# The block inverse of a chunked scan on compact 64x64 blocks, and attention in eight half units

**Trace summary.** The page is one execution under the profiler, slowest core; times in us unless marked ns, Lnnn a source line. Parts: engine busy times, 40 slices in busy tenths (PEclk is TensorE's granted clock), DMA queues, the critical chain, the costliest instruction groups (busy, mean ns, idle before and its releaser), DMA issues.

```text
span 3189.0 us, 40529 instructions
## 1 busy us (share of the span) xinstructions
PE 2982.5 (94%) x16544; PEld 2369.8 (74%) x16544; DVE 1621.7 (51%) x2512; ACT 1076.0 (34%) x1649; POOL 19.6 (1%) x57
## 2 busy tenths in 40 slices
PE   8789999878999979999999998899999999987998
PEld 7568876756887758888345997588877888665898
DVE  1644478164547853333697775633336333313654
ACT  1433277243336742121305232422214222212433
POOL 0000000000000000000000000000000000000000
PEclk9999999999999989999999999999999999998999
DMA  6457688455678932232212002322222222120452
GB/s 256 195 200 290 258 338 341 169 212 206 256 275 321 355 141 92 93 105 79 106 67 93 1 1 106 119 94 104 92 79 93 92 98 100 53 79 14 158 182 96
DMA packets 69102, 479.25 MB, mean 150 GB/s; under 512 B 7377, under 2 KB 10833, under 8 KB 11729
## 3 DMA queue, kind: packets, MB, share of 16 engines
q1 hardware_dynamic: 67616, 473.16, 40.0%
q10 hardware_dynamic: 1328, 3.90, 0.3%
HBM read 475.98 MB, written 1.05 MB: 150 GB/s over the span
## 4 chain that ended last, share of the span: by engine, by line
PE 77%; DVE 6%; PEld 6%; ACT 5%; issue 2%; DMA 2%; PEldq 2%; DVEq 0%; ACTq 0%; SPq 0%
PE ps L610 19%; PE ps L611 19%; PE ps L612 19%; PE ps L602 7%; PEld ps L602 5%; PE ps L2191 2%; PE ps L1892 1%; PE ps L1601 1%; PE ps L2234 1%; PE ps L916 1%; PE ps L1616 1%; PE ps L1979 1%; ACT w_hi L623 1%; PE ps L2233 1%; DMA ring<-in_moe_up 1%
## 5 line engine op out<-in xcount | busy, mean ns | idle before, releaser
L631 DVE TENSOR_TENSOR w_lo<-ring,w_hi 128x1024 fp32r<-128x1024 f32 x560 | 680.0, 1223 | 699.0 <-ACT w_hi L623 693.5
L623 ACT ACTIVATE w_hi<-ring 128x1024 fp32r<-128x1024 f32 x560 | 590.8, 1059 | 902.2 <-PE ps L612 751.8
L610 PE MATMUL ps<-x_hi,w_hi 128*128 128x512 f32 (+1 forms) x1472 | 539.1, 366 | 23.5 <-DVE x_lo L1038 12.0
L612 PE MATMUL ps<-x_hi,w_lo 128*128 128x512 f32 (+1 forms) x1472 | 537.9, 365 | 0.0
L611 PE MATMUL ps<-x_lo,w_hi 128*128 128x512 f32 (+1 forms) x1472 | 537.8, 365 | 0.0
L610 PEld LDWEIGHTS ps<-x_hi,w_hi 128*128 128x128 f32 x1472 | 279.9, 190 | 71.5 <-issue 24.2
L612 PEld LDWEIGHTS ps<-x_hi,w_lo 128*128 128x128 f32 x1472 | 279.5, 190 | 44.1
L611 PEld LDWEIGHTS ps<-x_lo,w_hi 128*128 128x128 f32 x1472 | 279.8, 190 | 43.6
L602 PE MATMUL ps<-HM,ring 128*128 128x256 f32 (+1 forms) x864 | 266.8, 471 | 9.6 <-ACT HM L1027 6.3
L610 PE MATMUL ps<-h_hi,w_hi 128*128 128x512 f32 (+1 forms) x704 | 255.2, 362 | 0.0
L611 PE MATMUL ps<-h_lo,w_hi 128*128 128x512 f32 (+1 forms) x704 | 255.2, 362 | 0.0
(11 more groups left out here) (409 smaller groups left out, 4244.9 us busy)
## 6 DMA issues: line engine op xcount, KB each, us to landing
ring<-in_moe_up SPq DMA_DIRECT2D x128, 1024.0 KB, 5.3
ring<-in_ff_up SPq DMA_DIRECT2D x88, 1024.0 KB, 4.8
ring<-in_ada SPq DMA_DIRECT2D x72, 1024.0 KB, 5.4
ring<-in_moe_down SPq DMA_DIRECT2D x64, 1024.0 KB, 5.4
ring<-in_ff_down SPq DMA_DIRECT2D x44, 1024.0 KB, 4.7
ring<-in_w_in SPq DMA_DIRECT2D x14, 1024.0 KB, 7.4
ring<-in_even_in SPq DMA_DIRECT2D x10, 1024.0 KB, 4.8
ring<-in_w_o SPq DMA_DIRECT2D x8, 1024.0 KB, 7.3
```

What stands on the lines that cost most here:

```text
L610: pe.matmul(dst, hi, xh, start=start, stop=False, skip_group_check=True)
L612: return pe.matmul(dst, lo, xh, start=False, stop=stop, skip_group_check=True)
L623: act.activation(w_hi[:, j % HALVES, :], ring[:, u % SLOTS, (j % 2) * D:(j % 2 + 1) * D], ACT.Copy)\
L631: dve.tensor_tensor(w_lo[:, j % HALVES, :], ring[:, u % SLOTS, (j % 2) * D:(j % 2 + 1) * D], w_hi[:, j % HALVES, :].bitcast(F32), ALU.subt ...
```

**Old kernel.**

| what | value |
|---|---|
| time, median of 3 | 3193.77 us (3191.13 to 3200.48) |
| the profiled execution's own span | 3189.0 us |
| TensorE busy | 2982.5 us, 94% |
| VectorE, ScalarE busy | 1621.7 us (51%), 1076.0 us (34%) |
| first attention, from its scores | 97.36 to 156.93 us |
| second attention, from the wait before it | 658.64 to 719.76 us, of which 11.02 us wait for a modulation weight in the chain |
| scan | about 1731 to 1936 us |
| third attention | 2873.94 to 2937.46 us |

**Task.**

```python
def dsa_group(dq, dk, dv, iq, ik, iw, slopes, n_keep):
    ...
        rel = jax.nn.relu(jnp.einsum('bthd,bsd->bths', iqb, ik) * (IDX_DIM ** -0.5))
        score = jnp.einsum('bths,bth->bts', rel, iwb).astype(jnp.float32)
        score = jnp.where(key_idx[None, None, :] <= tq[None, :, None], score, -jnp.inf)
        _, sel = lax.top_k(score, n_keep)
        ...
        s = s - slopes[None, :, None, None] * dist[:, None, :, :]
        p = jax.nn.softmax(s, axis=-1).astype(v_sel.dtype)
        return jnp.einsum('bhtk,btkd->bthd', p, v_sel)

def gated_delta_chunked(q, k, v, g, beta, state0):
    ...
    m = jnp.where(strict, jnp.einsum('nbhik,nbhjk->nbhij', k_beta, kc) * decay, 0.0)
    a = jnp.eye(C, dtype=f32) + m
    u = lax.linalg.triangular_solve(a, v_beta, left_side=True, lower=True, unit_diagonal=True)
    ...
        v_new = u_i - w_i @ S
        o = (q_i * jnp.exp(gc_i)[..., None]) @ S + at_i @ v_new
        S = S * jnp.exp(gl_i)[..., None, None] + jnp.swapaxes(kt_i, -1, -2) @ v_new
```

**Patch.** Three parts. The scan's inverse: the first six levels work on the two 64x64 blocks of the diagonal alone, stored compactly (64 columns a head), with two matmuls at opposite corners of the array for each one of before, and one subtraction for both inverses; only the last level, which joins the two blocks, is one 64x64 product a head. Attention: eight units of 1024 columns, scores in two pairs of banks, four score buffers, with scores three units ahead of the transposes. The indexer: both of its score products, their relu, and the whole search for the best keys move into the input projection, whose columns are put in another order, and the modulation sites of the attention stand elsewhere.

```diff
-PE_ORDER1 = "Q0 Q1 T0 B0 M0 Q2 T1 B1 M1 Q3 T2 B2 M2 T3 B3 M3".split()
-ACT_ORDER1 = "E0 P0 B0 E1 P1 B1 E2 P2 B2 E3 P3 B3".split()
-DVE_ORDER1 = "h1 a1 A0 b1 N0 A1 c1 O0 N1 A2 O1 N2 A3 O2 N3 O3".split()
-MOD_IN_ATTEND = {"Q1": 4, "T3": 4}
-MOD_BEFORE, MOD_AFTER = {"E0": "Q1"}, {"E3": "T3"}
-HEAD_AT = [4 * (h % 2) + 2 * (h % 4 // 2) + h // 4 for h in range(H)]
+UNITS = 8
+PE_UNITS = ["Q0", "Q1", "Q2"] + [x for u in range(UNITS) for x in [f"T{u}"] + [f"Q{u + 3}"] * (u + 3 < UNITS) + [f"B{u}", f"M{u}"]]
+ACT_UNITS = ["E0", "E1"] + [x for u in range(UNITS) for x in [f"P{u}", f"B{u}"] + [f"E{u + 2}"] * (u + 2 < UNITS)]
+DVE_UNITS = ["A0", "A1", "N0", "A2", "N1"] + [x for u in range(UNITS)
+                                              for x in [f"A{u + 3}"] * (u + 3 < UNITS) + [f"O{u}"] + [f"N{u + 2}"] * (u + 2 < UNITS)]
+HEAD_AT = [4 * (h % 4 // 2) + 2 * (h % 2) + h // 4 for h in range(H)]
...
+    ("ident64", 64), ("lvl0", (LEVELS - 1) * 64), ("lvl1", (LEVELS - 1) * 64)])
...
-        S1, PT1 = [s.take(2048), s.take(2048)], [s.take(16, P), s.take(16, P)]
+        S1, PT1 = [s.take(1024) for _ in range(4)], [s.take(8, P), s.take(8, P)]
-            names = ("Ks", "vn", "DEC", "MT", "AT", "XT", "Xi", "R")
+            names = ("Ks", "vn", "DEC", "MT", "AT", "XT", "R")
-            got.update({n: b.take(GH, P) for n in ("Yv", "Qs", "ET0", "ET1")})
+            got.update({"X": a.take(2, GH, 64), "Qs": b.take(GH, P)})
+            got.update({n: b.take(GH, 64) for n in ("Yv", "ET0", "ET1", "MTc")})
...
+            order = lambda index: ["c0", "c1", "c2", "rows", f"{index}0", "c3", "c4", "c5", "c6", "c7", f"{index}1"] + [f"c{c}" for c in range(8, 14)]
+            st = stage(n + "in", pe=order("I"), act=order("R"), dve=["h0"])
+            st.u0 = unit_count[0]
+            for c in (0, 1, None, 2, 3, 4, 5, 6):
+                tensor, at, width, last = (w["w_in_rows"], 0, DC * 72, "rows") if c is None else (w["w_in"], c, UNIT, f"c{2 * c + 1}")
+                streams.append((lambda picked, tensor=tensor[l], at=at: tensor[at], width, pe_done, st.v("pe", last)))
+                unit_count[0] += 1
+            stage(n + "rms", pe=["sums"], act=["sq", "inverse"])
...
-            stage(n + "attend", pe=PE_ORDER1, act=ACT_ORDER1, dve=[x for x in DVE_ORDER1 if x[0] not in "habc"])
-            for u, m in MOD_IN_ATTEND.items():
-                modulation_site(n + u, m, (6, 7))
+            stage(n + "attend", pe=PE_UNITS, act=ACT_UNITS, dve=DVE_UNITS)
+            modulation_site(n + "attend_first", 4, (6, 7))
+            modulation_site(n + "attend_last", 4, (2, 3))
...
+        def attend_pe(pe, name, scores, mix, S, PT, RB):
 
             st = enter(pe, name)
             flat = ps[:].rearrange("p a b -> p (a b)")
             n = name[:-len("attend")]
+            rope_, first, last = [n + x if n + x in sites else None for x in ("rope", "attend_first", "attend_last")]
+
+            def scored(u):
+                if u >= 2:
+                    pe.wait_ge(dve_done, st.v("dve", f"A{u - 2}"))
+                scores(pe, u).then_inc(pe_done, st.one("pe", f"Q{u}"))
+
+            scored(0)
+            if rope_:
+                modulation_turn(pe, site_banks[rope_], sites[rope_][0] // MOD_GROUP)
+                modulation_kept(pe, rope_)
+            scored(1)
+            scored(2)
+            if first:
+                modulation_product(pe, site_banks[first], sites[first][0] // MOD_GROUP)
+            for u in range(UNITS):
+                pe.wait_ge(act_done, st.v("act", f"E{u}"))
+                for b in range(8):
+                    ins = pe.transpose(flat[:, 2048 + b * P:2048 + (b + 1) * P], S[u % 4][:, b * P:(b + 1) * P], ident)
+                ins.then_inc(pe_done, st.one("pe", f"T{u}"))
+                if first and u == 0:
+                    modulation_turn(pe, site_banks[first], sites[first][0] // MOD_GROUP)
+                if u + 3 < UNITS:
+                    scored(u + 3)
+                pe.wait_ge(dve_done, st.v("dve", f"N{u}"))
+                if u:
+                    pe.wait_ge(act_done, st.v("act", f"B{u - 1}"))
+                elif first:
+                    modulation_kept(pe, first)
+                for i in range(2):
+                    ins = pe.matmul(ps[:, 7, i * P:(i + 1) * P], RB[:, u % 2, i, :], ident, start=True, stop=True)
+                ins.then_inc(pe_done, st.one("pe", f"B{u}"))
+                if last and u == UNITS - 1:
+                    modulation_product(pe, site_banks[last], sites[last][0] // MOD_GROUP)
+                pe.wait_ge(act_done, st.v("act", f"P{u}"))
+                if u:
+                    pe.wait_ge(dve_done, st.v("dve", f"O{u - 1}"))
+                mix(pe, u, PT[u % 2]).then_inc(pe_done, st.one("pe", f"M{u}"))
+            if last:
+                modulation_turn(pe, site_banks[last], sites[last][0] // MOD_GROUP)
             pe.drain().then_inc(pe_done, 1)
 
...
+            def powers(u):
+                act.wait_ge(dve_done, st.v("dve", f"A{u}"))
+                for h in range(heads):
+                    s_h = S[u % 4][:, h * keys:(h + 1) * keys]
+                    ins = act.activation(s_h, s_h, ACT.Exp, bias=less_max(u, h), accum_out=total(u, h))
+                ins.then_inc(act_done, st.one("act", f"E{u}"))
+
+            powers(0)
+            powers(1)
+            if first:
+                modulation_rows(act, copy, site_banks[first], sites[first][0] // MOD_GROUP)
+            for u in range(UNITS):
+                act.wait_ge(pe_done, st.v("pe", f"T{u}"))
+                copy(fl(PT[u % 2]), flat[:, 2048:3072]).then_inc(act_done, st.one("act", f"P{u}"))
+                if first and u == 0:
+                    modulation_keep(act, copy, site_banks[first], sites[first][0] // MOD_GROUP)
+                act.wait_ge(pe_done, st.v("pe", f"B{u}"))
+                copy(fl(RB[:, u % 2, :, :]), ps[:, 7, 0:2 * P]).then_inc(act_done, st.one("act", f"B{u}"))
+                if u + 2 < UNITS:
+                    powers(u + 2)
+            if last:
+                modulation_rows(act, copy, site_banks[last], sites[last][0] // MOD_GROUP)
+            act.drain().then_inc(act_done, 1)
+            if last:
+                modulation_keep(act, copy, site_banks[last], sites[last][0] // MOD_GROUP)
+
...
+        def attend_dve(dve, link, name, S, heads, scales, masks, RB, mx, inverse, spread_, outs):
...
+            scaled(0)
+            scaled(1)
+            divided(0)
+            scaled(2)
+            divided(1)
+            for u in range(UNITS):
+                if u + 3 < UNITS:
+                    scaled(u + 3)
+                dve.wait_ge(pe_done, st.v("pe", f"M{u}"))
+                dve.wait_ge(act_done, st.v("act", f"B{u}"))
+                dve.tensor_tensor(outs[u], ps[:, 6, 0:2 * P].rearrange("p (a b) -> p a b", a=2), RB[:, u % 2, :, :], ALU.mult)\
+                   .then_inc(dve_done, st.one("dve", f"O{u}"))
+                if u + 2 < UNITS:
+                    divided(u + 2)
...
+            for c in range(3):
+                columns_(c)
+            wt = unit_here(pe, st.u0 + 2)
             for t in range(TT):
-                ins = dot(pe, ps[:, 6 + t, 0:72], [(X[:, k, t * P:(t + 1) * P], wt[:, k * 72:(k + 1) * 72]) for k in range(DC)])
+                ins = dot(pe, ps[:, 3, t * P:t * P + 72], [(X[:, k, t * P:(t + 1) * P], wt[:, k * 72:(k + 1) * 72]) for k in range(DC)])
             ins.then_inc(pe_done, st.one("pe", "rows"))
+            pe.wait_ge(act_done, st.v("act", "c2"))
+            index_scores(pe, 0).then_inc(pe_done, st.one("pe", "I0"))
+            for c in range(3, 8):
+                columns_(c)
+            pe.wait_ge(act_done, st.v("act", "R0"))
+            index_scores(pe, 1).then_inc(pe_done, st.one("pe", "I1"))
+            for c in range(8, 14):
+                columns_(c)
             pe.drain().then_inc(pe_done, 1)
+
...
+        def in1_dve(dve, link, n):
+
+            st = enter(dve, n)
+            for t in range(TT):
+                dve.wait_ge(act_done, st.v("act", f"R{t}"))
+                last = head_sum(dve, link, t)
+                if t == 0:
+                    last.then_inc(dve_done, st.one("dve", "h0"))
+                    dve.wait_ge(dve_done, st.v("dve", "h0"))
+                else:
+                    link(last)
+                best_keys(dve, link, t, KEEP // 8)
+                select_keys(dve, link, t)
+            dve.drain().then_inc(dve_done, 1)
 
...
+            def blocks(bank, at, left, right):
+                for h in range(GH):
+                    for q in range(2):
+                        r = slice(64 * q, 64 * q + 64)
+                        ins = pe.matmul(ps[r, bank, at + 64 * h:at + 64 * h + 64], left(h)[r, :], right(h)[r, :], start=True, stop=True,
+                                        tile_position=(64 * q, 64 * q), skip_group_check=True)
+                return ins
+
+            def across(bank, from_, to, left, right):
```

(126 more changed lines are left out.)

155 lines of the change are left out of this document (81 added, 74 removed).

**Outcome.** The edit saved 2.5% of the run time.

The changed kernel takes 3112.58 us (median of 4 runs, 3105.15 to 3121.41) against 3193.04 us before (4 runs): a ratio of 0.9747, 95% interval 0.9723 to 0.977, 80.5 us less. The forecast was 3129 us with a range of 3095 to 3162. The profiled execution has a span of 3119.6 us and is the longest of the four, so the two traces differ by only 69.4 us (3189.0 to 3119.6).

What follows compares the result with a forecast made beforehand. TensorE was taken to bound the scan (busy 195.06 of 205 us), a chain with TensorE waits the attentions. Scan 30 us plus attentions with indexer 35 us make 65: 3194 - 65 = 3129 us, range 3095 to 3162.

Steps and rivals of the forecast that it cites:

- the attention with the indexer: Three attentions plus the indexer's move: 12, 8, 13 and about 2 us less, sum 35 us.
- The scan, forecast at 30 us: Scan: 6 us less for each of 4 tiles over five levels, last level about 1.5 more; 30 of 205, between 0 and 60.
- the price of a small product: Scan levels: 0.045 us an instruction, 96 a level, 4.3 us plus waits, 4.8 us a level against 6.0.
- both kinds of halving add up: Scan levels: half-width and 64-row savings combine to 0.031 us an instruction, 3.0 us; ScalarE and VectorE chain sets about 3.7.
- the last level, forecast to give 1.5 us a tile: Scan's last level: 16 small instructions in place of 32 full ones, adding about 1.5 us of gain.
- The attentions, forecast at 33 us: Scores three half units ahead put powers and copies beside TensorE, leaving its own work and some 5 us fill and drain.
- The second attention: Second attention: 8 us less, as the modulation weight's late arrival stays.
- the third attention's clock of 0.87: Third attention: TensorE idle 16.3 of 63 us at clock 0.87; 13 us less forecast.
- The indexer's move, forecast at 2 us of gain: Indexer moved into the input projection: about 2 us less, as VectorE is idle during the projection.
- The strongest way to the other side: Scan: small tiles don't pair, some 0.09 us each, 8.6 us a level, about 50 us lost: 3207 us; slower by over 0.3%: 0.03.

**Why the prediction was right in the outcome, and where its terms were off.**

The forecast was 3129 us, 65 us less; measured were 3112.6 us, 80.5 less, 16 us below the forecast and inside the range of 3095 to 3162. The main cause is twofold and additive: with the compact inverse alone the kernel took 3151.3 us, 41.8 less, and with the attention's half units and the moved indexer alone 3153.5 us, 39.6 less; together 81.4, against 80.5 for the whole. Of the 16 us that the forecast missed, 12 are the scan's and 5 those of the attention with the indexer (35 forecast, 39.6 measured). The second is so near partly by luck: the attentions gave more than forecast, and the indexer's move, by itself, costs.

**The scan, forecast at 30 us, gave 42.** The term that was mis-sized is the price of a small product: 96 small instructions a level for 48 full ones of 0.11 us. The forecast put the bounds at 0.062 us (no gain) and 0.031 (both kinds of halving add up) and took 0.045. Measured were 0.029 us. In one tile the five levels took 28.5 us before and 16.9 after, without the full products between them: 5.7 and 3.4 us a level, where 6.0 and 4.8 had been forecast (6.0 was read from a level with a wait of 0.50 us, which only two of the five have). The price alone accounts for it: 48 x 0.111 is 5.3 us, 96 x 0.029 is 2.8. The reason is that products at opposite corners run at the same time: with one corner's products left out, 8 instructions took the 0.47 us that 16 take with both. By the Trainium skill, TensorEngine Tiling (Array Packing), section Key Properties, different tiles load weights and multiply independently and in parallel; the 0.47 us for 8 and for 16 instructions agree.

**Of what the levels gave, a part was lost again.** The five levels save 11.6 us a tile and the products of level 0 another 0.7; a tile takes 9.4 us less (49.8 to 40.4 us). First, the last level, forecast to give 1.5 us a tile, gave none: 4.4 us before, 4.7 after. The forecast counted 16 small instructions for 32 full ones there; there are 32 of each. They stand at one corner in runs of eight, 0.065 us each, and the chain product, copy, product, subtraction has nothing beside it, so the shorter products only made waits of 0.63 and 1.58 us (0.49 before). Second, the clock: where it fell from 2.4 to 1.2 GHz behind these waits, the granted clock was 0.50 to 0.56 for some 5 us a tile, 8 full instructions took 2.08 us for 1.15, and the stretch from the last level to the next tile's first small products 11.8 us for 9.8. The remaining 0.6 us are the full products between the levels, which take 1.98 us instead of 1.79 for 16. With the waits filled by products that nobody reads, the clock behind the last level stayed at 1.00 in all four tiles. Yet the scan then took 174.0 us, and so it did in another run without filler and with the same scan code, where the clock stayed at 1.00 behind one such wait of three; so what filling is worth in time is not shown. The forecast spoke of no clock in the scan.

**The attentions, forecast at 33 us without the indexer's move, gave 43.5 in the trace** (13.1, 12.8 and 17.6 us; 12, 8 and 13 were forecast). The mechanism was right: TensorE waited on the chain of powers, transposes and copy, though the wait before the transposes was 0.79 us and not again the 1.97 of the one before the spread. The gain has two halves. The way from the first scores to the first transposes went from 18.1 to 12.1 us in the first two and from 17.2 to 8.5 us in the third, 21 us in all. That comes with the half units and, in the first two, with powers taken before the modulation's copies: it stayed when the powers were taken one half unit ahead instead of two. No run separates the size of the units from the order of the steps there. The other half, the steady part, comes from taking the powers two ahead: with one ahead a half unit took 5.23 us instead of 3.76 and the kernel 20.4 us more. The second attention was forecast at 8 us because the modulation's weight came late; it arrives nearly as late (its product ends at 669.1 us, 670.8 before), but the powers of two half units are then ready, so the transposes start at once. The third had a wait that the forecast did not name: TensorE stood 5.01 and 3.16 us until VectorE had scaled the unit before, and 0.40 us after the change. The clock there was 0.62 (2873 to 2887 us) and 0.79 (2887 to 2902), so that the scores took 5.4 to 6.5 us for x8 in three of four units and 3.6 in the last; the forecast named the third attention's clock of 0.87 but had no term for it. Now it is 0.94. How much of the 17.6 us is the clock's was not separated.

**The indexer's move, forecast at 2 us of gain, is a loss by itself.** That VectorE is idle during the projection was true, and said nothing: the search had not been what the attention waited for. Before, the first scaling started at 103.4 us, three microseconds late for the search, but ScalarE took the first powers only at 110.3 us, after the modulation's copies, whose last weight's product ended at 107.7 us. Moved alone, the indexer cost 9.7 us (3201.7 against 3192.0); the scores started 4.1 us later. Whether the new attention would have waited for the search at its old place was not tried.

**The strongest way to the other side**, small products that don't pair and cost 0.09 us, was wrong as a price, and its time of 3207 us doesn't quite follow from its own terms (3194 + 50 - 35 is 3209). A like figure did show in another way. With one corner alone, a quarter of the array, the clock fell to 0.51 inside the levels, 8 instructions took 0.85 us there, 0.106 each, and the kernel took 3130.2 us.

What stays open: the changed kernel's four runs spread over 16 us, and the trace that was read is the longest. The run with filled waits was 11.5 us faster; its scan accounts for 3.2 at most, and the same scan code took 177.3 and 174.0 us in two traces.

**What to carry to other kernels.**

Where a matrix is block diagonal, products of its two blocks at opposite corners of the array cost one product's time: price the pair, and look whether the order of issue lets both corners have work. Price the serial tail as well: here a step whose products were halved, but which waits on three engines in turn, saved nothing, and the clock often fell behind its waits. Before moving work out of an engine's way, find in the trace the wait that ends last; here a weight's transfer and a copy ended after the search, and moving the search gained nothing. And before a few microseconds are put down to an edit, look how much the same stretch of code differs between two traces: here 3.2 us of 177.

**What the runs showed of the hardware.**

The two corners run ahead of each other: with four products (8 instructions) in a row at each corner, products of the next step started between those of the one before, at steps of 0.057 us in each stream, and the pairing was only partly lost (0.036 us an instruction instead of 0.029). By the Trainium skill, TensorE: Matmul & The Clock Gate, section The mechanism, matmuls start in program order and only weight loads are pulled ahead; the rows of that run, which show products of the later step starting among those of the earlier, don't fit this, and the measurement decides.

The clock followed more than waits. In the changed kernel a level's waits of 0.85 and 0.25 us with both corners at work left it at 1.00; with one corner at work, and waits of 0.75 and 0.26 us, it fell to 0.51 and stayed there for 24 us, with TensorE busy throughout. Nor did one wait always do the same. Behind the 1.58 us at the end of a tile's last level x8 took 2.07 to 2.08 us in three tiles of the changed kernel, and 1.16 and then 1.06 us in one tile of the run with powers one ahead. A wait inside the levels of 1.76 us left the clock at 1.00 in the changed kernel (1816.91 us), and so did one of 2.05 us in the run with powers one ahead (1828.79 us), but one of 2.00 us came before a clock of 0.66 in the run whose tile ends were filled. So these traces give no length of wait that is safe.
